# Conformer and gMLP step on eight cores: first halves of convolution tiles 4 to 7 moved within SBUF, and the layer norm behind them reordered

## The chip, the cores and the metric

The kernel runs on the 8 cores of one Trainium2 chip. Each core computes its own share (one of eight prompt sequences of 2048 positions, and 64 sample rows) and no core waits for another, but they share HBM. The metric is device time in microseconds (us) of the slowest core, the median of several runs.

## The reference

Two layers of width 1024. Layer 0 mixes tokens with a Conformer convolution module, layer 1 with a spatial-gating MLP; a SwiGLU of width 2816 follows each. The change touches the convolution module's second half and the start of the first SwiGLU:

```python
a = h @ w_pw1 + b_pw1
glu = a[..., :D] * sigmoid(a[..., D:])
conv = depthwise_conv(concat([ctx, glu]), w_dw, width=31) + b_dw
y = silu(layernorm(conv, ln_g, ln_b))     # over the 1024 channels
x = x + y @ w_pw2 + b_pw2
x = x + (silu(rms(x) @ w_gate) * (rms(x) @ w_up)) @ w_down
```

The convolution is depthwise over 31 positions; the layer norm needs the mean and the variance over all 1024 channels of a position.

## The kernel before, in words

**Tiling.** Activations lie with channels on the partitions: 8 channel tiles c of 128, and 2112 columns in five tiles t (four of 512 prompt columns, t = 4 with 64 sample columns). XT holds x in float32, HT the bf16 operand of the products.

**Convolution.** The gated rows go through a DRAM scratch `gsc` and come back as GA with 16 channels x 8 phases on the partitions, so that the depthwise convolution becomes products with small block matrices WTB. `conv(c)` on TensorE (line 537) makes 8 groups of channel tile c; ScalarE's `conv` (L961) evicts each into a staging tile STG of [128, 8, 272] float32 (`stg(c)`, line 414: two STG buffers up to c = 5, the two HT halves for c = 6 and 7), squares it (CCQ, L968, L977), and VectorE adds pairs (CCB, CCP, L1285 to L1302) for TensorE's sums over channels (`conv_stat`, L529 and L530, in PS[0] and PS[1]). Of the 272 columns the first 144 (HCS) are the first half (tiles 0, 1 and 4), the other 128 the second half (tiles 2 and 3).

**The round trip.** STG must be brought back to one channel on a partition: CH0 and CH1, [128, 8, 8, 144 or 128] float32. SP writes each STG to the DRAM scratch `csc` in two parts (`conv_out`, L1881; `conv_out_last`, L1872, for c = 7) and reads it back by halves (`conv_in`, L1896). CH0 and CH1 lie over buffers that the convolution uses, so some reads wait for its end.

**Statistics.** When the last sum is in, `conv_mean` (ScalarE, L987 and L988) copies the mean, `conv_var` (VectorE, L1320 and L1322) makes the variance, `conv_root` (ScalarE, L993 to L997) the inverse root; each value is split into three bf16 pieces packed in one row tile (`pieces`, VectorE, L1326 to L1331). The columns come in two parts, FIRST (64 columns, tile 0) and OTHERS (208, the rest). TensorE spreads the packed rows over all partitions into PSUM (`spread`, L564; `spread_mean`, `spread_root`). `hold_two` (line 568) takes two PSUM banks out of the ring for that.

**Scaling and product.** For each tile, VectorE subtracts the mean (`ln_sub`, L1341) and multiplies by the root (`ln_mul`, L1351) in steps of two channel tiles; ScalarE's `ln_silu` (L1013) writes HT; TensorE's second pointwise product (`pw2_group`, L612: several outputs at once, channel by channel; `pw2`, L628) follows, and VectorE adds the result to XT (`add_pw2`, L1379). Squares (L933), `norm_stat` (L465), `root` (L941, L945) and `norm` (L1226) make the RMS norm named "f0", and `gate_up` (L437), `gate` (L1028) and `hidden` (L1392) are the first SwiGLU's.

**What sets the order.** Each engine's instructions are an order written out by hand, at the end of its function; each waits on semaphores named by event (`n.at`). PSUM banks are taken from a ring, and a product waits until its bank's last reader is done. SP and GpSimd (POOL) only issue DMAs in this stretch, also in a written order: a wait holds everything behind it on that queue. GpSimd loads weights: w_gate (L1830) and w_up (L1832) of the first slice, into space that the convolution used. In VectorE's order tile 0's norm takes five steps, with three subtractions ahead of the second part's root pieces:

```python
pieces(RS2, RS3, FIRST, 0, 6, 7)
ln_sub(0, 0, 3)
dve.wait_ge(*n.at("la", 4, 1))
pieces(RS2, RS3, OTHERS, 1, 6, 7)
ln_mul(0, 0, 3)
ln_both(0, 3, 5)
ln_both(1, 0, 2)
```

Of the kernel before, what the change touches and what calls it, by code (L numbers as in the profile page):

```python
# [23 lines left out]
NPH = 8  # L24
# [9 lines left out]
NST = 2  # L34
# [6 lines left out]
LAST = 4  # L41
FIRST, OTHERS = slice(0, 64), slice(64, UC)
# [152 lines left out]
def build(known=None):  # L195
# [33 lines left out]
    csc = nc.dram_tensor("csc", [8, 128, NPH, UC], F32, kind="Internal").ap()  # L229
# [171 lines left out]
    def ln_steps(t):  # L401
        if t == 4:
            return [(0, 8)]
        if t == 0:
            return [(0, 2), (2, 4), (4, 6), (6, 7), (7, 8)]
        return [(c, c + 2) for c in range(0, 8, 2)]
# [24 lines left out]
    def tensor(pe):  # L431
# [136 lines left out]
        def hold_two(t):  # L568

            two = [banks.ring[(banks.turn + i) % len(banks.ring)] for i in range(2)]  # L570
            for which, before in enumerate(banks.leave(two)):
                pe.wait_ge(*n.at("free", *before))
                banks.of[("row", t, which)] = two[which]
            return {b: ("bcm" if which == 0 else "bcr", t) for which, b in enumerate(two)}

        def spread_mean(t):
            if t == 0:
                pe.wait_ge(*n.at("self"))
                pe.wait_ge(*n.at("l", 4, 0))
            elif t == 1:  # L580
                pe.wait_ge(*n.at("l", 4, 1))
            elif t == 3:
                pe.wait_ge(*n.at("lns", 2, ln_end(2)))
            spread(PS[banks.of[("row", t, 0)]], "bcm", MEAN3, t)

        def spread_root(t):
            if t == 0:
                pe.wait_ge(*n.at("l", 7, 0))
            elif t == 1:
                pe.wait_ge(*n.at("l", 7, 1))  # L590
# [235 lines left out]
        for which in range(2):  # L826
            banks.of[("row", 0, which)] = which
        spread_mean(0)
        spread_root(0)
        held = hold_two(1)  # L830
# [7 lines left out]
        banks.join({0: ("bcm", 0), 1: ("bcr", 0)})  # L838
# [4 lines left out]
        banks.join(held)  # L843
        held = hold_two(2)
# [76 lines left out]
    def scalar(act):  # L921
# [63 lines left out]
        def conv_mean():  # L985
            act.wait_ge(*n.at("cst", 7, 1))
            act.copy(out=MEAN[:], in_=PS[0][:, 0:UC]).then_inc(*n.tick("la", 0))  # L987
            act.copy(out=HIGH, in_=PS[0][:, 0:UC]).then_inc(*n.tick("la", 1))  # L988

        def conv_root(cols, part):  # L990
            if part == 0:
                act.wait_ge(*n.at("l", 2))
            act.activation(out=RS2[:, cols], in_=RS2[:, cols], func=AF.Ln, bias=EPST[:, 1:2], scale=1.0).then_inc(*n.tick("la", 2, part))  # L993
            act.wait_ge(*n.at("la", 2, part))
            act.wait_ge(*n.at("l", 3, part))
            act.activation(out=HIGH[:, cols], in_=RS2[:, cols], func=AF.Exp, scale=-0.5).then_inc(*n.tick("la", 3, part))
            act.activation(out=RS2[:, cols], in_=RS2[:, cols], func=AF.Exp, scale=-0.5).then_inc(*n.tick("la", 4, part))  # L997

        def ln_silu(t):
            if t == 0:  # L1000
                act.wait_ge(*n.at("cvo6", "both"))
            if t == 2:
                act.wait_ge(*n.at("cvl0", "both"))
                act.wait_ge(*n.at("cvl1", "both"))
# [216 lines left out]
    def vector(dve):  # L1221
# [96 lines left out]
        def conv_var():  # L1318
            dve.wait_ge(*n.at("la", 0))
            dve.tensor_tensor(out=RS2[:], in0=MEAN[:], in1=MEAN[:], op=ALU.mult).then_inc(*n.tick("l", 1))  # L1320
            dve.wait_ge(*n.at("l", 1))
            dve.tensor_tensor(out=RS2[:], in0=PS[1][:, 0:UC], in1=RS2[:], op=ALU.subtract).then_inc(*n.tick("l", 2))  # L1322

        def pieces(value, out, cols, part, low, done):

            dve.scalar_tensor_tensor(out=value[:, cols], in0=HIGH[:, cols], scalar=KEEP[:, 1:2], in1=value[:, cols],  # L1326
                                     op0=ALU.mult, op1=ALU.add).then_inc(*n.tick("l", low, part))
            dve.wait_ge(*n.at("l", low, part))
            dve.tensor_copy(out=MID[:, cols], in_=value[:, cols]).then_inc(*n.tick("l", done + 1, part))
            dve.wait_ge(*n.at("l", done + 1, part))  # L1330
            dve.scalar_tensor_tensor(out=out[:, cols], in0=MID[:, cols], scalar=KEEP[:, 2:3], in1=value[:, cols],  # L1331
                                     op0=ALU.mult, op1=ALU.add).then_inc(*n.tick("l", done, part))
# [23 lines left out]

        def ln_both(t, lo, hi):
            for i in range(lo, hi):
                ln_sub(t, i, i + 1)
                ln_mul(t, i, i + 1)  # L1360
# [144 lines left out]
        pieces(MEAN, MEAN3, FIRST, 0, 3, 4)  # L1505
        pieces(MEAN, MEAN3, OTHERS, 1, 3, 4)
        dve.wait_ge(*n.at("la", 4, 0))
        pieces(RS2, RS3, FIRST, 0, 6, 7)
        ln_sub(0, 0, 3)
        dve.wait_ge(*n.at("la", 4, 1))  # L1510
        pieces(RS2, RS3, OTHERS, 1, 6, 7)
        ln_mul(0, 0, 3)
        ln_both(0, 3, 5)
        ln_both(1, 0, 2)
        add_pw2(0, 0)
        add_pw2(0, 1)
        ln_both(1, 2, 3)
        for m in range(2, 5):
            add_pw2(0, m)
        ln_both(1, 3, 4)  # L1520
        for m in range(5, 8):
            add_pw2(0, m)
        ln_sub(4)
        ln_mul(4)
        for m in range(4):
            add_pw2(1, m)
        for i in range(4):
            ln_both(2, i, i + 1)
            add_pw2(1, 4 + i)
        add_sample(("p2", 4, 7), ("x1", 4, 7))  # L1530
        norm("f0", 0)
        for m in range(4):
# [207 lines left out]
    def gpsimd(pool):  # L1740
# [21 lines left out]

        def load_block(i):
# [63 lines left out]
        load_p(1)  # L1827
        pool.wait_ge(*n.at("cv", 7, 7))
        pool.wait_ge(*n.at("ch1_5"))
# [20 lines left out]
    def sync(sp):  # L1850
# [254 lines left out]
```

## Time and profile before

| | us |
|---|---|
| median of 3 runs | 1462.16 |
| lowest, highest of the runs | 1461.49, 1485.18 |
| profiled execution, own time | 1462.97 |
| its span (core 1, the slowest) | 1461.9 |
| spans of the eight cores | 1456.6 to 1461.9 |

| engine | busy us | share of span |
|---|---|---|
| PE (TensorE matmul) | 1409.3 | 96% |
| DVE (VectorE) | 730.3 | 50% |
| ACT (ScalarE) | 453.0 | 31% |
| POOL (GpSimd) | 49.0 | 3% |

The profile is of one execution. The span goes from the first to the last instruction of a core; the execution's own time is 1.1 us more. A timeline row gives the start, the duration, the engine, the line, what is written and read, and in brackets the idle time before and what ended it. Matmuls of one row are merged; their ends are modelled.

### The profile page before, as it was taken

To read this page: it belongs to the slowest core of one execution; us is meant where nothing else is said; L and a number is where in the kernel's file an instruction comes from. 1 tells how busy PE (TensorE), PEld (TensorE's weight loads), DVE (VectorE), ACT (ScalarE), POOL (GpSimd) and SP (SyncE) were. 2 spreads that over 40 slices of the span, in tenths; PEclk is the share of its full clock that TensorE was granted. 3 is DMA by queue.
4 is the path that set the end of the run, shared out by engine and by line. 5 is a ranking of instruction groups with operands and counts; after the bars stand their busy time and mean duration, and the time that the engine had idled before them with its cause. 6 is when DMAs were issued, how large, how long until landed. Compare 5 with 4: busy or idle time off the path is not lost.

```text
span 1461.9 us, 23406 instructions; the slowest of 8 cores (1456.6 to 1461.9 us)
## 1 busy us (share of the span) xinstructions
PE 1409.3 (96%) x8504; PEld 697.0 (48%) x8504; DVE 730.3 (50%) x1169; ACT 453.0 (31%) x679; POOL 49.0 (3%) x105
## 2 busy tenths in 40 slices
PE   5899969999999999999999999999999999999996
PEld 2366554344444444445444455544444444444554
DVE  3654368655526463144477565443624313425358
ACT  4644365641110101100446346542010111010254
POOL 0110000000000000000000000000000000000000
PEclk9999979999999999999999999999999999999998
DMA  9685799133204030213027577840313013111005
GB/s 216 129 179 160 197 244 194 24 59 59 76 1 87 2 58 15 55 33 59 1 58 137 97 126 132 151 88 0 65 24 58 15 18 70 26 33 30 1 32 207
DMA packets 58844, 117.53 MB, mean 80 GB/s; under 512 B 4479, under 2 KB 42879, under 8 KB 51022
## 3 DMA queue, kind: packets, MB, share of 16 engines
q0 software_dynamic: 12672, 67.77, 26.4%
q1 hardware_dynamic: 46062, 48.27, 11.1%
q8 instruction: 72, 1.18, 0.3%
q14 instruction: 38, 0.31, 0.1%
HBM read 161.05 MB, written 24.44 MB: 127 GB/s over the span
## 4 chain that ended last, share of the span: by engine, by line
PE 89%; DVE 4%; DMA 3%; issue 2%; ACT 2%; SPq 0%; DVEq 0%; ACTq 0%; POOLq 0%
PE ps L437 70%; PE ps L514 6%; PE ps L747 4%; PE ps L549 2%; PE ps L465 1%; DMA XT<-xt 1%; PE ps L628 1%; DMA GA<-gsc 1%; PE ps L612 1%; DVE HT L1226 1%; PE ps L449 1%; DVE CH L1341 1%; DVE YF L1734 1%; PE ps L485 1%; PE ps L773 1%
## 5 line engine op out<-in xcount | busy, mean ns | idle before, releaser
L437 PE MATMUL ps<-HT,RB 128*128 128x512 bf16 (+1 forms) x3392 | 728.8, 375 | 0.0
L437 PEld LDWEIGHTS ps<-HT,RB 128*128 128x128 bf16 x3392 | 328.4, 98 | 377.6 <-issue 0.7
L437 PE MATMUL ps<-HID,RB 128*128 128x512 bf16 (+1 forms) x1440 | 306.8, 375 | 0.3 <-DVE HID L1392 0.3
L1403 DVE TENSOR_TENSOR XT<-ps,XT 128x512 f32<-128x512 f32 (+1 forms) x328 | 218.7, 678 | 77.2 <-PE ps L437 76.4
L437 PEld LDWEIGHTS ps<-HID,RB 128*128 128x128 bf16 x1440 | 140.3, 98 | 161.8 <-issue 0.6
L1392 DVE TENSOR_TENSOR HID<-ps,SGB 128x512 bf16<-128x512 f32 (+2 forms) x114 | 64.7, 581 | 227.7 <-PE ps L437 210.1
L1392 DVE TENSOR_TENSOR HID<-ps,SG 128x512 bf16<-128x512 f32 (+1 forms) x110 | 64.0, 595 | 204.2 <-PE ps L437 172.8
L1028 ACT ACTIVATE SGB<-ps 128x512 f32<-128x512 f32 (+2 forms) x114 | 57.6, 509 | 341.0 <-PE ps L437 340.1
L1028 ACT ACTIVATE SG<-ps 128x512 f32<-128x512 f32 (+1 forms) x110 | 57.2, 521 | 336.6 <-PE ps L437 335.2
L933 ACT ACTIVATE HT<-XT 128x1024 bf16<-128x1024 f32 (+2 forms) x64 | 80.3, 1267 | 101.8 <-PE ps L437 41.4
L1226 DVE SCALAR_TENSOR_TENSOR HT<-XT,VEC,RSTD 128x512 bf16<-128x512 f32 x112 | 75.8, 747 | 44.5 <-ACT RSTD L945 44.5
L514 PE MATMUL ps<-HT,RA 128*128 128x512 bf16 x416 | 91.1, 379 | 0.0
L514 PEld LDWEIGHTS ps<-HT,RA 128*128 128x128 bf16 x416 | 40.3, 98 | 48.2
L747 PE MATMUL ps<-RB,HT 128*128 128x512 bf16 x256 | 60.5, 379 | 0.3 <-DVE HT L1436 0.3
L1256 DVE SCALAR_TENSOR_TENSOR GST<-ps,VEC,SIG 128x512 bf16<-128x512 f32 x32 | 24.0, 751 | 62.0 <-ACT SIG L952 62.0
L628 PE MATMUL ps<-HT,RP 128*128 128x512 bf16 x192 | 45.0, 391 | 3.7 <-ACT RSTD L941 1.3
L549 PE MATMUL ps<-GA,WTB 128*128 128x256 bf16 x320 | 45.1, 278 | 3.2 <-DMA GA<-gsc 2.2
L465 PE MATMUL ps<-HT,ONESM 128*128 128x512 bf16 (+1 forms) x132 | 33.2, 380 | 14.7 <-ACT HT L933 14.6
L952 ACT ACTIVATE SIG<-ps,VEC 128x512 f32<-128x512 f32 (+1 forms) x40 | 23.6, 610 | 66.0 <-PE ps L514 61.0
L747 PEld LDWEIGHTS ps<-RB,HT 128*128 128x128 bf16 x256 | 24.8, 98 | 30.7 <-issue 1.4
L1436 DVE TENSOR_TENSOR HT<-ps,U 128x512 bf16<-128x512 f32 x32 | 19.5, 683 | 31.2 <-ACT U L1073 20.9
L1446 DVE SCALAR_TENSOR_TENSOR XT<-ps,VEC,XT 128x512 f32<-128x512 f32 x32 | 23.6, 750 | 21.0 <-PE ps L437 20.9
(172 smaller groups left out, 918.2 us busy)
## 6 DMA issues: line engine op xcount, KB each, us to landing
RB<-w_in POOLq DMA_DIRECT2D x16, 1024.0 KB, 12.9
RB<-w_gate POOLq DMA_DIRECT2D x10, 1024.0 KB, 12.2
RB<-w_up POOLq DMA_DIRECT2D x10, 1024.0 KB, 12.8
RB<-w_down POOLq DMA_DIRECT2D x10, 1024.0 KB, 9.2
RB<-w_out POOLq DMA_DIRECT2D x8, 1024.0 KB, 15.1
csc<-STG SPq DMA_DIRECT2D x12, 544.0 KB, 9.4
y_p<-YF SPq DMA_DIRECT2D x6, 1024.0 KB, 4.4
CH<-csc SPq DMA_DIRECT2D x8, 576.0 KB, 7.0
```

What stands on the lines that cost most here:

```text
L437: ins = pe.matmul(PS[b][:, :cols], w, x, start=(i == 0), stop=(i == len(pairs) - 1))
L465: ins = pe.matmul(PS[b][:, :w], ONESM[:], ht(t, c), start=(c == 0), stop=(c == last))
L514: ins = pe.matmul(PS[b][:, :w], RA[W_SLOT[c]][:, i, k, :], x, start=(k == 0), stop=(k == 7))
L549: pe.matmul(o, wt[:, g % 2, s, :], ga[:, g, 4 - s:4 - s + UP].rearrange("p (a u) -> p a u", a=2), start=(s == 0), stop=(s == NSH - 1))
L628: ins = pe.matmul(PS[b][:, :w], RP[m // 2][:, k, (m % 2) * 128:(m % 2) * 128 + 128], ht(t, k), start=(k == 0), stop=(k == 7))
L747: pe.matmul(PS[b][:nb, :], ht(t, k, None, ii * 128, nb), wv[:, k, :], start=(k == 0), stop=False)
L933: act.activation(out=ht(t, c0, c1), in_=xtile(t, c0, c1), func=AF.Square).then_inc(*n.tick("sqa", site, t, c0))
L1028: act.activation(out=sg[:, :w], in_=PS[banks.of[("gm", l, s, j, t)]][:, :w], func=AF.Silu) \
L1226: dve.scalar_tensor_tensor(out=ht(t, c), in0=xtile(t, c), scalar=vcol(GAIN[site], c), in1=rstd_of(site, t), op0=ALU.mult, op1=ALU.mult).th ...
L1256: ins = dve.scalar_tensor_tensor(out=g[:, :, 64 * t:64 * t + 64], in0=a1[:].rearrange("p (q u) -> p q u", q=NPH), scalar=vcol(V_B1A, c), i ...
L1392: dve.tensor_tensor(out=HID[l][:, j, t0:t0 + w], in0=PS[banks.of[("um", l, s, j, t)]][:, :w], in1=sg[:, :w], op=ALU.mult).then_inc(*n.tick ...
L1403: dve.tensor_tensor(out=xtile(t, m), in0=PS[banks.of[("dm", l, s, t, m)]][:, :w], in1=xtile(t, m), op=ALU.add).then_inc(*n.tick("xd", l, s ...
```

## The change

- **SP and GpSimd.** Tiles 4 to 7 no longer write their first half to DRAM. Each is moved from STG to CH0 by 8 DMAs within SBUF, one for each group b, each as soon as ScalarE has evicted the group: tiles 4 and 5 on GpSimd's queue, 6 and 7 on SP's (`conv_move`). The second halves of tiles 4 to 6 are written alone (`conv_out_high`) and read back as before; that of tile 7 is moved within SBUF too. On SP, the writes of tile 4 now stand behind the load of tile 7's input (`shuffle_in(7)`) instead of ahead of it. `csc` has 7 tiles instead of 8.
- **Statistics.** Mean copy, variance, root and pieces are done for FIRST on ScalarE and VectorE as before; for OTHERS ScalarE copies both rows and GpSimd makes variance and pieces, in 12 operations on 208 columns, behind its 16 moves. ScalarE makes OTHERS' root as before.
- **VectorE's order.** Tile 0 has four steps of two channel tiles, and each subtraction stands a step ahead of its multiply. `add_pw2` of the last tile alternates with them. Norm "f0" of tile 0 is split around two adds. `ln_mul(3)` stands ahead of the first two `hidden`.
- **TensorE's order.** The four banks of tiles 0 and 1's rows are held from the start (banks 0, 1 and two more). `norm_stat("f0", 4)` stands behind the products of tile 3.
- GpSimd's load of w_gate waits for the second read into CH1, not the sixth.

The diff, cut to what the text speaks of:

```diff
 SP
+        def conv_out_high(c):
+            sp.wait_ge(*n.at("cve", c, 7))
+            sp.dma_start(out=csc[c].rearrange("(b i) q u -> (i q) b u", b=8)[:, :, HCS:UC], in_=stg(c)[:, :, HCS:UC]) \
+                .then_inc(*n.tickd(HIGH_SEM[c], c))
+        def conv_move(h, c):
+            lo, w = (0, HCS) if h == 0 else (HCS, HC)
+            for b in range(8):
+                if h == 0:
+                    sp.wait_ge(*n.at("cve", c, b))
+                sp.dma_start(out=CH[h][16 * b:16 * b + 16, c], in_=stg(c)[:, b, lo:lo + w]).then_inc(*n.tickd(f"ch{h}_{c}", b))
...
         shuffle_out(7)
-        conv_out(4, 0)
-        conv_out(4, 1)
         shuffle_in(7)
-        conv_out(5, 0)
-        conv_out(5, 1)
-        sp.wait_ge(*n.at("gso1", 7))
-        conv_in(0, 4)
-        conv_out(6, 0)
-        conv_out(6, 1)
-        conv_in(0, 5)
-        conv_out_last(0, 0)
+        conv_out_high(4)
+        conv_out_high(5)
         sp.wait_ge(*n.at("cv", 5, 7))
-        conv_in(0, 6)
-        conv_out_last(1, 0)
...
+        conv_move(0, 6)
+        conv_out_high(6)
+        sp.wait_ge(*n.at("cv", 6, 7))
+        conv_move(0, 7)
...
-        for c in range(4, 8):
+        for c in range(4, 7):
             conv_in(1, c)
+        conv_move(1, 7)
 GpSimd
+        pool.wait_ge(*n.at("gso1", 7))
+        for c in (4, 5):
+            for b in range(8):
+                pool.wait_ge(*n.at("cve", c, b))
+                pool.dma_start(out=CH[0][16 * b:16 * b + 16, c], in_=STG[c % NST][:, b, 0:HCS]).then_inc(*n.tickd(f"ch0_{c}", b))
+            n.mark((f"ch0_{c}",), (f"ch0_{c}", 7))
+        pool.wait_ge(*n.at("la", 5))
+        pool.tensor_tensor(out=RSTD[:, OTHERS], in0=MEAN[:, OTHERS], in1=MEAN[:, OTHERS], op=ALU.mult).then_inc(*n.tick("lp", "v", 0))
+        pool.wait_ge(*n.at("lp", "v", 0))
+        pool.wait_ge(*n.at("la", 7))
+        pool.tensor_tensor(out=RS2[:, OTHERS], in0=RS2[:, OTHERS], in1=RSTD[:, OTHERS], op=ALU.subtract).then_inc(*n.tick("lp", "v", 1))
+        pieces(MEAN, MEAN3, "m")
+        pool.wait_ge(*n.at("la", 4, 1))
+        pieces(RS2, RS3, "r")
 ScalarE, conv_mean and conv_root
-            act.copy(out=MEAN[:], in_=PS[0][:, 0:UC]).then_inc(*n.tick("la", 0))
-            act.copy(out=HIGH, in_=PS[0][:, 0:UC]).then_inc(*n.tick("la", 1))
+            act.copy(out=MEAN[:, FIRST], in_=PS[0][:, FIRST]).then_inc(*n.tick("la", 0))
+            act.copy(out=HIGH[:, FIRST], in_=PS[0][:, FIRST]).then_inc(*n.tick("la", 1))
+            act.copy(out=MEAN[:, OTHERS], in_=PS[0][:, OTHERS]).then_inc(*n.tick("la", 5))
+            act.copy(out=HIGH[:, OTHERS], in_=PS[0][:, OTHERS]).then_inc(*n.tick("la", 6))
...
+            if part == 0:
+                act.copy(out=RS2[:, OTHERS], in_=PS[1][:, OTHERS]).then_inc(*n.tick("la", 7))
 TensorE
         def spread_mean(t):
...
             elif t == 1:
-                pe.wait_ge(*n.at("l", 4, 1))
+                pe.wait_ge(*n.at("lp", "m", 4))
...
-        norm_stat("f0", 4)
         for m in range(8):
             pw2(3, m)
+        norm_stat("f0", 4)
         norm_stat("f0", 2)
 VectorE
+        subs(0, 0)
+        subs(0, 1)
+        muls(0, 0)
+        subs(0, 2)
+        muls(0, 1)
+        subs(0, 3)
+        muls(0, 2)
+        muls(0, 3)
+        subs(1, 0)
+        subs(1, 1)
+        muls(1, 0)
         add_pw2(0, 0)
         add_pw2(0, 1)
...
-        norm("f0", 0)
-        for m in range(4):
+        norm("f0", 0, range(0, 4))
+        add_pw2(2, 0)
+        add_pw2(2, 1)
+        norm("f0", 0, range(4, 8))
+        for m in range(2, 4):
             add_pw2(2, m)
         ln_sub(3)
         for m in range(4, 8):
             add_pw2(2, m)
-        hidden(0, 0, 0, 0)
-        hidden(0, 0, 1, 0)
         ln_mul(3)
-        hidden(0, 0, 2, 0)
-        hidden(0, 0, 3, 0)
+        for j in range(4):
+            hidden(0, 0, j, 0)
```

GpSimd's `pieces` makes each of the two fused VectorE operations in two (multiply by KEEP into RSTD, then add), and the conversion in one: five operations, each waiting for the one before.

## Rows read from the trace of the kernel before

**Rows 1.** The page: busy time by engine, and PE's busy tenths in 40 slices

```profile
PE 1409.3 (96%) x8504; PEld 697.0 (48%) x8504; DVE 730.3 (50%) x1169; ACT 453.0 (31%) x679; POOL 49.0 (3%) x105
...
PE   5899969999999999999999999999999999999996
```

**Rows 2.** Windows of core 1: us, busy (instructions) by engine, granted clock, DMA share, GB/s

```profile
200.00:250.00 50.00, 38.68 (x239) 19.27 (x238) 40.82 (x58) 28.53 (x49) 1.58 (x3) 0.81 0.98 217
250.00:300.00 50.00, 45.58 (x282) 20.90 (x281) 37.96 (x49) 27.13 (x32) 0.00 (x0) 1.00 0.23 37
```

**Rows 3.** Timeline of PE, core 1: start, us, instructions, idle before and its releaser

```profile
195.50 0.71 PE L549 MATMUL ps<-GA,WTB 128*128 128x256 bf16 x5 [2.16 <-DMA GA<-gsc]
...
197.13 1.23 PE L549 MATMUL ps<-GA,WTB 128*128 128x256 bf16 x5
...
210.91 1.01 PE L564 MATMUL ps<-HT,SELB 128*128 128x64 bf16 x16 [1.56 <-DVE HT L1331]
...
217.64 4.08 PE L612 MATMUL ps<-HT,RP 128*128 128x512 bf16 x12 [5.72 <-ACT HT L1013]
...
257.09 1.30 PE L612 MATMUL ps<-HT,RP 128*128 128x512 bf16 x4 [0.62 <-ACT HT L1013]
...
266.67 3.61 PE L628 MATMUL ps<-HT,RP 128*128 128x512 bf16 x16 [1.14 <-DVE XT L1379]
...
288.02 0.38 PE L628 MATMUL ps<-HT,RP 128*128 128x512 bf16 x1 [0.33 <-ACT HT L1013]
...
298.28 1.89 PE L628 MATMUL ps<-HT,RP 128*128 128x512 bf16 x8 [1.31 <-ACT RSTD L941]
```

**Rows 4.** Timeline of VectorE (DVE), core 1, first statistics to first multiplies

```profile
206.75 0.44 DVE L1320 TENSOR_TENSOR RS<-MEAN 128x272 f32<-128x272 f32 x1 [1.12 <-ACT MEAN L987]
...
208.53 0.43 DVE L1326 SCALAR_TENSOR_TENSOR MEAN<-HT,KEEP,MEAN 128x208 f32<-128x208 bf16 x1
...
209.79 0.28 DVE L1326 SCALAR_TENSOR_TENSOR RS<-HT,KEEP,RS 128x64 f32<-128x64 bf16 x1
...
210.72 3.48 DVE L1341 TENSOR_TENSOR CH<-CH,ps 128x1024 f32<-128x1024 f32 x3
214.12 0.43 DVE L1326 SCALAR_TENSOR_TENSOR RS<-HT,KEEP,RS 128x208 f32<-128x208 bf16 x1
...
215.38 3.48 DVE L1351 TENSOR_TENSOR CH<-CH,ps 128x1024 f32<-128x1024 f32 x3
```

**Rows 5.** Timeline of ScalarE (ACT), core 1

```profile
188.75 1.60 ACT L961 ACTIVATE HT<-ps,VEC 128x272 f32<-128x272 f32 x4
...
208.49 0.24 ACT L997 ACTIVATE RS<-RS 128x64 f32<-128x64 f32 x1
...
216.68 5.86 ACT L1013 ACTIVATE HT<-CH,VEC 128x512 bf16<-128x512 f32 x8 [5.29 <-DVE CH L1351]
...
246.78 1.52 ACT L1013 ACTIVATE HT<-CH,VEC 128x512 bf16<-128x512 f32 x2 [2.22 <-DVE CH L1351]
```

**Rows 6.** Core 6: its span, a window (columns as rows 2), its first product

```profile
core 6: 1461.7 us, clock 0.989
...
195.00:200.00 5.00, 5.00 (x78) 4.55 (x77) 3.65 (x6) 4.37 (x9) 0.00 (x0) 1.00 1.10 262
...
217.96 5.21 PE L612 MATMUL ps<-HT,RP 128*128 128x512 bf16 x12 [5.72 <-ACT HT L1013]
```

**Rows 7.** DMA issues on SP (timeline, core 1), and us to landing of the small ones

```profile
205.50 5.51 SPq L1896 DMA_DIRECT2D CH<-csc  x3
...
387.31 3.56 SPq L1976 DMA_DIRECT2D TRI<-trisc  x8
...
TRI<-trisc SPq DMA_DIRECT2D x8, 8.0 KB, 2.1
```

**Rows 8.** GpSimd (POOL), core 1: a select by form, and a DMA issue

```profile
L1841 POOL TENSOR_SCALAR_AFFINE_SELECT TRN<-ONF 128x128 f32<-128x128 f32 x1 | 0.5, 521 | 0.1
...
181.21 0.53 POOL L1761 DMA_DIRECT2D GAH<-sch  x1 [19.99 <-PE ps L553]
```

More of the change, by code:

```diff
@@ L41 @@
 LAST = 4
+HIGH_SEM = {4: "cvo0_0", 5: "cvo1_0", 6: "cvo0_1"}
 FIRST, OTHERS = slice(0, 64), slice(64, UC)
@@ L566, in spread, with hold_two @@
             ins.then_inc(*n.tick(key, t))
-        def hold_two(t):
+        def hold_two():
             two = [banks.ring[(banks.turn + i) % len(banks.ring)] for i in range(2)]
-            for which, before in enumerate(banks.leave(two)):
+            for before in banks.leave(two):
                 pe.wait_ge(*n.at("free", *before))
-                banks.of[("row", t, which)] = two[which]
-            return {b: ("bcm" if which == 0 else "bcr", t) for which, b in enumerate(two)}
+            return two
         def spread_mean(t):
@@ L579, in spread_mean @@
                 pe.wait_ge(*n.at("l", 4, 0))
+                pe.wait_ge(*n.at("la", 6))
             elif t == 1:
-                pe.wait_ge(*n.at("l", 4, 1))
+                pe.wait_ge(*n.at("lp", "m", 4))
+                pe.wait_ge(*n.at("la", 7))
             elif t == 3:
@@ L825, in tensor @@
         down0 = [RB[4][:].rearrange("p (j n) -> p j n", j=4)[:, j, :] for j in range(4)]
-        for which in range(2):
-            banks.of[("row", 0, which)] = which
+        rows = [0] + hold_two()
+        rows.insert(2, 1)
+        for i in range(4):
+            banks.of[("row", i // 2, i % 2)] = rows[i]
         spread_mean(0)
         spread_root(0)
-        held = hold_two(1)
         spread_mean(1)
@@ L837, in tensor @@
         pw2_group(0, range(4), spread_next)
-        banks.join({0: ("bcm", 0), 1: ("bcr", 0)})
+        banks.join({rows[0]: ("bcm", 0), rows[1]: ("bcr", 0)})
         for m in range(4, 8):
@@ L842, in tensor @@
         pw2_group(1, range(2), lambda k: None)
-        banks.join(held)
-        held = hold_two(2)
+        banks.join({rows[2]: ("bcm", 1), rows[3]: ("bcr", 1)})
+        for which, b in enumerate(hold_two()):
+            banks.of[("row", 2, which)] = b
         spread_mean(2)
@@ L1355, in ln_mul @@
                 n.mark(("free", "bcs"), ("lnm", 4, 0))
[L1357 to L1360, printed above, removed]
         def bias_sample(key, v):
@@ L1761, in hr_load, with pieces @@
             pool.dma_start(out=GAH[c % 3][:].rearrange("p g u b -> p (g u b)"), in_=sch[:, c, :]).then_inc(*n.tickd(f"hr{c % 3}", c))
+        def pieces(value, out, k):
+            for i, (part, keep, to) in enumerate(((HIGH, 1, value), (MID, 2, out))):
+                if i == 1:
+                    pool.tensor_copy(out=MID[:, OTHERS], in_=value[:, OTHERS]).then_inc(*n.tick("lp", k, 2))
+                    pool.wait_ge(*n.at("lp", k, 2))
+                pool.tensor_scalar(out=RSTD[:, OTHERS], in0=part[:, OTHERS], scalar1=KEEP[:, keep:keep + 1], scalar2=None,
+                                   op0=ALU.mult).then_inc(*n.tick("lp", k, 3 * i))
+                pool.wait_ge(*n.at("lp", k, 3 * i))
+                pool.tensor_tensor(out=to[:, OTHERS], in0=RSTD[:, OTHERS], in1=value[:, OTHERS], op=ALU.add) \
+                    .then_inc(*n.tick("lp", k, 3 * i + 1))
+                pool.wait_ge(*n.at("lp", k, 3 * i + 1))
         def load_block(i):
```

122 lines of the change are left out of this document (60 added, 62 removed).

## The prediction

> **What bounds the kernel now.** I read the page first: TensorE (PE) is busy for 96% of the span, and after the sixth of 40 slices (219 us) its line of tenths is nines almost to the end [rows 1]. So a change is worth what it takes out of PE's gaps, and only where PE has gaps; what happens beside a busy PE is worth nothing. The windows of two stages show where they are [rows 2]: from 200 to 250 us PE works 38.68 of 50 us at a granted clock of 0.81, from 250 to 300 us it works 45.58 of 50. That is 15.7 us of idle time, plus the clock. All the edits lie here: the end of the convolution, the layer-norm statistics, and the second pointwise product of the five tiles.
>
> Then the timeline of PE through this stretch, for the waits by name [rows 3]: 2.16 us for the input of convolution tile 7 (GA from gsc), 1.56 and 5.72 us ahead of the first product (it starts at 217.64 us), and in the stage behind it 0.62, 1.14, three times 0.33 and 1.31 us. Then VectorE's timeline [rows 4]: from 206.75 to the silu at 216.68 [rows 5] VectorE never rests, so the 5.72 us wait is VectorE's work, piece by piece. The first silu waits for VectorE's multiply, not for a DMA.
>
> Last the other cores, as the time is that of the slowest one [rows 6]. Core 6 is 0.2 us shorter than core 1, but PE has no gap from 195 to 200 us there: it reaches tile 7 later than core 1 and finds its input. Its first product starts at 217.96 us, like core 1's at 217.64. So a gain in the wait for tile 7 shortens core 1 and not core 6, and the slowest core gets only what both get.
>
> **The change part by part.** The sum is made against the profiled execution, 1462.97 us (its span 1461.9 and 1.1 around it). That execution lies 0.81 above the median of the runs, 1462.16.
>
> *Statistics of the first part ahead (64 of 272 columns; the rest on GpSimd).* Leaving VectorE's path before the first scaled chunk: the mean pieces of the other 208 columns, from 208.53 to 209.79, 1.26 us; their root pieces, from 214.12 to 215.38, 1.26 us; the third subtraction, a third of the 3.48 us at 210.72, 1.16 us, because the order is now subtract, subtract, multiply [rows 4]. The two variance operations fall from 272 to 64 columns, 0.44 to 0.28 each, 0.3 us; but with the mean pieces gone VectorE stands about 0.2 us for ScalarE's root. Sum 3.8 us. The silu moves from 216.68 to 212.9 and PE from 217.64 to 213.8. (The root's pieces now end at 209.4; three steps of 1.16 us follow.) The group of products runs as before, since the later multiplies of tile 0 move by 3 us or more too: one fewer pair of half-size steps, no third piece between.
>
> *The other 208 columns on GpSimd.* PE's second spread of the mean now stands in PE's order ahead of the first product and waits for GpSimd. It needs ScalarE's copy of the squares' row, which stands behind the root of the first part: that ended at 208.73 us [rows 5] and ends some 0.3 earlier now, and the copy takes about 0.4, so 208.8; then six GpSimd operations, then the spread, some 0.5 us (1.01 for two [rows 3]). Against PE's 213.8 this leaves 4.5 us, 0.75 for each operation. The trace has no arithmetic on GpSimd. From below: VectorE's 0.43 us for 208 columns [rows 4]. From above: the select of 128 columns took 0.521 us [rows 8], which is 0.85 for 208, and twice that, 1.7, where there are two inputs (three of the six). I take 0.6 with 0.1 between, nearest to the select without its share for two inputs: 4.2 us, and no wait. At the upper end, 3 x 1.8 + 3 x 0.95 = 8.25 us, it is 3.7 us. The five operations for the root end some 3.5 us later, and PE asks for them only after twelve products (4.08 us [rows 3]). Hidden. The trace here is silent on such operations; the Trainium skill (GPSIMD Engine Reference, section 3.1) puts a two-input add at about twice VectorE's time. An estimate by that page, doubling VectorE's durations, gives six operations of 4.9 us, 0.4 us late: the sum would be 0.4 us higher.
>
> *Moves within SBUF in place of the round trip.* A first half was written with its tile to DRAM and read back. Now each of tiles 4 to 7 takes 8 moves of 16 destination partitions, 128 runs of 576 B; tile 7's second half too. That is 40 DMAs, 16 issued by GpSimd, 24 by SP. SP's cost of an issue: eight DMAs into 16 partitions each took 3.56 us, 0.45 us each; each landed in 2.1 us but carried 8 KB [rows 7]. 24 x 0.45 = 10.8 us on SP, most of it while it waits for ScalarE's next group anyway. GpSimd's sixteen (0.53 us each [rows 8]) are over by about 191 us, 16 us ahead of its arithmetic. The runs are no more than before (1024 written or moved, 1024 written and read back for the second half), and the bytes are fewer. Three reads of second halves took 5.51 us to issue, 1.8 us for 1024 runs: this is the rate of the full queue [rows 7]. At that rate a tile's moves are done in 1.8 us, and the last of tile 7, issued at about 205, lands well before the fourth subtraction of tile 0, at 215.2 (five steps after 209.4). None of the first halves was waited for before, so this edit alone takes no wait from the pair of engines that counts. Value 0; the upper end is the second rival.
>
> What it does bring: the load of tile 7's input now goes out ahead of tile 4's writes, with 1.1 MB (128 x 8 x 272 x 4 B) less before it. I expect it in time. On core 1 that is worth 2.16 us and the clock's fall behind it: twenty matmuls of 256 columns, of which five took 0.71 us at full clock and 1.23 in its fall [rows 3]. ScalarE's chain through tile 7 is the next limit and gives back some 0.5: 3.1 us. On core 6: 0.
>
> *Subtractions a step early, add, multiply, subtract in turn.* The stage from 218 to 257 us keeps PE and VectorE both full. The new order lets VectorE do tile 2's first subtraction in a gap instead of after add 3, so tile 2's silu ends some 4 us ahead and PE's 0.62 us wait at 257.09 goes. Two adds inside the norm free banks before PE asks: the 1.14 us at 266.67 goes [rows 3].
>
> *Fourth tile's scaling ahead of the gate products.* It moves from behind two gate products into VectorE's idle time before them. ScalarE can then start tile 3's silu right behind its two gates: the three waits of 0.33 go, 1.0 us. The statistic of the sample tile, moved behind tile 3's products, no longer holds a bank that ScalarE frees only after a whole norm: the 1.31 us at 298.28 goes. What is late next there is that statistic's own root; I find 10 us of cover for it.
>
> Sum of these four waits: 0.62 + 1.14 + 1.0 + 1.31 = 4.1 us. On core 6: 3.8 + 4.1 = 7.9. On core 1: 11.0. The slowest is then core 6, 1453.8 us of span; 1462.97 - 7.9 = 1455.1 for the profiled execution, and 0.8 less for the median: **1454.3 us**.
>
> **The rivals.**
> - *GpSimd late (A).* Each operation over 0.75 us holds PE before the first product. For it: no such operation in the trace, and a select at the upper reading is 0.85. Against: it needs the dear end. With half of the 3.7 us and a little more at the root's spread, 2.4 us: 1456.7.
> - *Moves one at a time (B), the other side.* If a move holds the queue until it has landed, 2.1 us each [rows 7], then tiles 6 and 7 need 16 x 2.1 + 3.6 for two writes, from 189.3 (the first group of tile 6 is out of ScalarE, [rows 5]) to 226.5, where the fourth subtraction wants them at 215.2: 11.3 late. The second halves queue behind, 7 x 1.8 + 8 x 2.1 = 29.4, and come at 255.9, when tile 2's silu (246.78 [rows 5], then due at 243 + 11.3) wants them: 1.6 more. 1454.3 + 12.9 = 1467.2. Costs begin at 1.4 us a move, slower than before begins at 1.9. Against: full-queue reads ran at 1.8 us for a thousand runs. The Trainium skill (SBUF — State Buffer, the DMA port swizzle) says that 16 partitions reach 4 of 16 ports, 109 GB/s at most. An estimate by that page is 0.68 us for a move's 74 KB, 5.4 for a tile instead of 1.8; that is still under 1.4, but it is what speaks for B, and no run here shows it.
> - *Tile 7's input helps the slowest core too (C).* Which cores wait there differs by when their loads came. Where both late cores wait, the gain is 11.0: 1451.2.
> - *The four waits come back (D).* PE runs closer behind VectorE, and other banks are late: only 3.8 is kept: 1458.4.
>
> **How the numbers follow.** Forecast 0.48; C 0.22; A 0.13; D 0.09; B 0.08. The range goes from 1449.5 (C with a shorter half-clock stretch) to 1461.5 (A at its upper end with part of D); B is left out. A measurement of this kernel can tell about 2% from no change, 29 us; no case but a mishap outside this list gets there: faster 0.01, within 0.98, slower 0.01.
>
> **What would show it.** Right: PE's first product of the stage at about 213.8 on core 6 and 210.7 on core 1; no wait for GA; the waits at 257, 266, 288 and 298 gone. Wrong: PE waiting for GpSimd ahead of or after the twelve products (A); VectorE waiting for CH from HT or STG (B); PE waiting for banks or silus at new places (D).

## The result, and the profile of the changed kernel

| | before | after |
|---|---|---|
| median of 16 runs each, us | 1461.62 | 1457.37 |
| ratio, 95% interval | | 0.9963 [0.9954, 0.9973] |
| profiled execution, us | 1462.97 | 1458.68 |
| its slowest core | core 1, 1461.9 | core 1, 1457.6 |
| its fastest core | 1456.6 | 1446.2 |

It is 4 to 5 us faster (the medians lie 4.25 us apart, the ratio stands for 5.4). The forecast was 1454.3 us, and 1457.37 lies inside its range. The ratios, and the counts of executions below, leave out those in which one die ran at a lower clock (one of these 16 of the changed kernel). The cores say more than the median. Before, all eight lay within 5.3 us of each other; now they are spread over 11.4. The cores' list of the profiled execution (span, mean granted clock of TensorE):

```profile
core 0: 1448.0 us, clock 0.994
core 1: 1457.6 us, clock 0.990
...
core 4: 1454.6 us, clock 0.991
core 5: 1446.2 us, clock 0.993
...
core 7: 1451.3 us, clock 0.992
```

Five cores are at 1446.2 to 1450.0 us (those left out here among them), and three late ones, 1, 4 and 7, stand above them, of which the slowest is the time. It is the same in the other executions: four of fifteen ended at 1450.3 to 1452.6 us, the other eleven at 1455.4 to 1459.2. So the question is what core 1 has that core 0 has not.

The timeline of PE on core 1 answers it (columns as [rows 3]):

```profile
200.71 1.22 PE L548 MATMUL ps<-GA,WTB 128*128 128x256 bf16 x5 [7.08 <-DMA GA<-gsc]
...
203.11 1.23 PE L548 MATMUL ps<-GA,WTB 128*128 128x256 bf16 x5
...
205.96 0.71 PE L548 MATMUL ps<-GA,WTB 128*128 128x256 bf16 x5
...
211.29 0.28 PE L529 MATMUL ps<-CCP,BLK 128*128 128x272 bf16 x1
213.93 0.39 PE L563 MATMUL ps<-HT,SELB 128*128 128x64 bf16 x8 [2.36 <-DVE RS L1333]
...
218.90 0.58 PE L563 MATMUL ps<-HT,SELB 128*128 128x64 bf16 x8 [3.22 <-POOL HT L1801]
219.66 5.28 PE L612 MATMUL ps<-HT,RP 128*128 128x512 bf16 x12 [0.18 <-issue]
...
239.75 1.30 PE L612 MATMUL ps<-HT,RP 128*128 128x512 bf16 x4 [0.51 <-ACT HT L1019]
...
259.00 10.52 PE L628 MATMUL ps<-HT,RP 128*128 128x512 bf16 x48
...
271.32 13.98 PE L436 MATMUL ps<-HT,RB 128*128 128x512 bf16 x64
285.13 13.98 PE L628 MATMUL ps<-HT,RP 128*128 128x512 bf16 x64
...
300.90 11.39 PE L436 MATMUL ps<-HT,RB 128*128 128x512 bf16 x52
```

The wait for tile 7's input, 2.16 us before [rows 3], is 7.08 us now, and the first matmuls behind it run at half speed again: five took 1.23 us at 203.11 and 0.71 at 205.96. Behind that, the waits that the change was made against are gone: the bracket ahead of the first product is gone (it was 5.72 us; a spread that waits 3.22 us for GpSimd stands there instead), and so are the waits at 257, 266, 288 and 298 us. One small new wait of 0.51 us stands at 239.75. Two windows of core 1 (columns as [rows 2]) put the clock beside it:

```profile
197.00:204.00 7.00, 3.29 (x25) 2.41 (x26) 0.00 (x0) 0.98 (x2) 0.00 (x0) 0.54 1.05 241
...
250.00:300.00 50.00, 50.00 (x309) 24.08 (x308) 39.57 (x52) 25.92 (x31) 0.35 (x1) 1.00 0.18 37
```

From 197 to 204 us the granted clock is 0.54, close to the lower of its two levels (1.2 GHz), right behind the idle 7 us; from 250 to 300 us PE has no gap at all, where it worked 45.58 of 50 us before [rows 2].

The input's load is late on some cores only. The DMA issues of SP and of GpSimd on core 1, then on core 5 (start, duration of the issue, queue, line):

```profile
176.06 0.46 SPq L1918 DMA_DIRECT2D gsc<-GST  x1
...
182.04 0.36 SPq L1924 DMA_DIRECT2D GA<-gsc  x1
...
181.49 0.53 POOL L1790 DMA_DIRECT2D GAH<-sch  x1 [20.00 <-PE ps L552]
182.01 0.54 POOL L1784 DMA_DIRECT2D RP<-w_pw  x1
182.67 8.41 POOL L1874 DMA_DIRECT2D CH<-STG  x16
```

```profile
174.79 0.34 SPq L1918 DMA_DIRECT2D gsc<-GST  x1
...
179.97 0.36 SPq L1924 DMA_DIRECT2D GA<-gsc  x1
...
180.38 0.53 POOL L1790 DMA_DIRECT2D GAH<-sch  x1 [20.15 <-PE ps L552]
180.89 0.54 POOL L1784 DMA_DIRECT2D RP<-w_pw  x1
181.53 8.41 POOL L1874 DMA_DIRECT2D CH<-STG  x16
```

And how long each took to land (KB each, median us from issue to landing), core 1 first, then core 5:

```profile
CH<-STG POOLq DMA_DIRECT2D x16, 72.0 KB, 9.5
...
GA<-gsc SPq DMA_DIRECT2D x1, 544.0 KB, 18.1
RP<-w_pw POOLq DMA_DIRECT2D x1, 512.0 KB, 11.5
```

```profile
CH<-STG POOLq DMA_DIRECT2D x16, 72.0 KB, 7.3
...
GA<-gsc SPq DMA_DIRECT2D x1, 544.0 KB, 4.3
RP<-w_pw POOLq DMA_DIRECT2D x1, 512.0 KB, 8.9
```

The same load of 544 KB takes 4.3 us on core 5 and 18.1 on core 1. On core 5 SP issues it 0.9 us ahead of GpSimd's weight load RP (512 KB) and 1.6 ahead of GpSimd's 16 moves; on core 1 it is issued with RP, 0.6 ahead of the moves. So it was on all cores: those on which it went out some 0.9 us ahead of RP, and ahead of GAH too (0, 2, 3, 5 and 6), had it in 4.1 to 7.0 us; those on which RP went out within 0.11 us of it (1, 4 and 7) had it in 18.1, 15.5 and 12.8 us, and waited 7.08, 4.46 and 1.74 us. Which comes first is decided within the core. GpSimd waits for the end of tile 4's convolution and issues GAH (128 KB) 5.4 to 5.6 us after SP has issued the write of `gsc`, on every core. SP waits for that write to land (on core 1 until 181.97, by the chain), and issues the load 5.0 to 5.2 us after the write on the five quick cores and 5.8 to 6.0 us after it on the three late ones. So some 0.7 us in one write decide it.

### The profile page after: what moved, and what is told of

Read it like the earlier page. It is cut to its first block, busy times and chain, and to the rows that moved or that the text cites. A ratio compares the mean times of both kernels' runs of the same rounds, so it can differ in the third digit from the quotient of the medians.

```text
span 1457.6 us, 23471 instructions; the slowest of 8 cores (1446.2 to 1457.6 us)
## 1 busy us (share of the span) xinstructions
PE 1407.5 (97%) x8504; PEld 697.4 (48%) x8504; DVE 727.0 (50%) x1161; ACT 453.7 (31%) x682; POOL 64.9 (4%) x133
## 4 chain that ended last, share of the span: by engine, by line
PE 92%; DMA 2%; DVE 2%; ACT 1%; issue 1%; POOL 0%; SPq 0%; DVEq 0%; ACTq 0%; POOLq 0%
PE ps L436 71%; PE ps L513 6%; PE ps L747 4%; PE ps L628 2%; PE ps L464 2%; PE ps L548 2%; DMA GA<-gsc 1%; PE ps L484 1%; PE ps L612 1%; PE ps L448 1%; DMA XT<-xt 1%; DVE YF L1763 1%; PE ps L773 1%; PE ps L748 1%; PE ps L777 0%
## 5 line engine op out<-in xcount | busy, mean ns | idle before, releaser
L1448 DVE SCALAR_TENSOR_TENSOR XT<-ps,VEC,XT 128x512 f32<-128x512 f32 x32 | 23.5, 749 | 21.1 <-PE ps L436 21.0
## 6 DMA issues: line engine op xcount, KB each, us to landing
RB<-w_in POOLq DMA_DIRECT2D x16, 1024.0 KB, 11.6
```

## The experiments

Ten kernels ran on three chips: the first four on one, the next four on another, the last two on a third. The kernel before, on the same chips, took 1463.30, 1462.31 and 1461.96 us. Ratios are against it, with their 95% interval.

**First group: what makes the load late.** The theory: GpSimd's moves, issued 0.6 us behind it, crowd it. The rivals: the weight load RP, the width of the moves' destinations, the writes of SP behind it.

*Moves held until the load has landed.*

```diff
-        pool.wait_ge(*n.at("gso1", 7))
+        pool.wait_ge(*n.at("gsi1", 7))
```

> GpSimd's 16 moves of tiles 4 and 5 start only when the load of tile 7's input has landed, not when its write has. Theory (moves issued 0.6 us behind the load take its bandwidth; on cores where they came 1.56 us behind it landed in 4 to 5 us, where 0.6 to 0.75 us in 13 to 18): no core waits over 0.5 us for that load, every core's span is 1445 to 1450 us, and the time is about 1450, 7 under the changed kernel's 1457.4. Rival (the weight load of 512 KB issued beside it, or SP's own two writes behind it, crowd it): the wait stays at up to 7 us on some cores and the time at 1456 to 1459. Second rival (the moves come too late for the subtractions): all cores longer than 1450, VectorE waiting for them.

1451.88 us, 0.9922 [0.9907, 0.9937]. The cores lie at 1447.8 to 1449.8 us, and none waits for GA. Where the load is issued 0.9 us ahead of RP it lands in 4.5 or 4.6 us, elsewhere (0.4 ahead to 0.4 behind) in 9.2 to 10.6. On core 2 VectorE waits 1.06 us for one of SP's moves of tiles 6 and 7, a small wait that the changed kernel has on no core. On core 1 (landings, columns as above):

```profile
CH<-STG POOLq DMA_DIRECT2D x14, 72.0 KB, 5.0
...
GA<-gsc SPq DMA_DIRECT2D x1, 544.0 KB, 10.6
RP<-w_pw POOLq DMA_DIRECT2D x1, 512.0 KB, 10.9
```

*The weight load behind the moves.*

```diff
         hr_load(7)
-        load_p(1)
...
             n.mark((f"ch0_{c}",), (f"ch0_{c}", 7))
+        load_p(1)
```

> The 512 KB load of product weights (RP) that GpSimd issues just ahead of the moves goes behind them; the moves stay. Theory (moves crowd the load): little changes, or it gets worse, as the moves start 0.5 us earlier: one or two cores of a run still at 1454 to 1458, time 1456 to 1459. Rival (the weight load crowds it): no waits for the load, time about 1450.

1451.49 us, 0.9924 [0.9909, 0.9939]: as good, with the moves where they were. The load lands in 4.4 to 6.7 us, on one core in 8.9, and none waits. In this profile it went out ahead of GAH, the quick order, on six of the eight cores; on the two others it landed in 6.7 and 8.9 us. That no core waits in the late order either rests also on the times: all four executions lie at 1450.80 to 1452.67 us, where only four of fifteen of the changed kernel do. So the theory that the moves alone crowd it fell. Moves and weight load together are too much, and taking away either is enough, because PE comes to tile 7 some 11 us after the issue (200.71 - 7.08 - 182.04 = 11.6 on core 1 of the changed kernel).

*Moves of the same bytes into 128 partitions.* Channels of tiles 4 and 5 land in other places, so this kernel's output is not the reference's; only its time and landings are read.

```diff
-                pool.dma_start(out=CH[0][16 * b:16 * b + 16, c], in_=STG[c % NST][:, b, 0:HCS]).then_inc(*n.tickd(f"ch0_{c}", b))
+                pool.dma_start(out=CH[0][:, c, b, :], in_=STG[c % NST][:, b, 0:HCS]).then_inc(*n.tickd(f"ch0_{c}", b))
```

> GpSimd's 16 moves write 128 partitions each instead of 16: the same 128 runs of 576 B, from the same source and on the same queue, so channels of tiles 4 and 5 land in other places and these tiles' values are not the reference's. Theory (how many runs on GpSimd's queue, wherever they go): waits for the load as in the changed kernel, time 1456 to 1459. Rival (16 destination partitions make the moves slow, and they clog the engines for the load): a load that lands in 6 us or less on every core, time about 1450, and the moves themselves land in clearly less than their 7 to 10 us.

1453.58 us, 0.9929 [0.9909, 0.9949]: between. On the four cores where the load was issued behind RP it landed in 11.3 to 13.4 us, and only core 1 waited, 2.50 us:

```profile
CH<-STG POOLq DMA_DIRECT2D x16, 72.0 KB, 6.3
...
GA<-gsc SPq DMA_DIRECT2D x1, 544.0 KB, 13.4
```

The moves land in 6.3 us instead of 9.5 on core 1, and over all cores in 5.3 to 6.4 instead of 6.5 to 9.5. The Trainium skill (SBUF — State Buffer, "Door 1: The DMA port swizzle") says that a transfer's bandwidth depends on how many of 16 ports its partitions reach; by it, 16 neighbouring partitions reach 4 ports. The rows agree in direction: the narrow moves are the slower ones. The width looks like a part of the lateness and is not all of it: the late loads land in 11.3 to 13.4 us, those of the changed kernel in 12.8 to 18.1, one execution each.

*SP's writes of tile 4 held until the load has landed.*

```diff
         shuffle_in(7)
+        sp.wait_ge(*n.at("gsi1", 7))
         conv_out_high(4)
```

> SP's writes of the second halves of tiles 4 and 5 wait until the load of tile 7's input has landed; GpSimd's moves stay as they are. Theory (moves crowd the load): the load still takes 12 us or more on some cores, time 1455 to 1459. Rival (the writes crowd it): no waits, time about 1450.

1456.37 us, 0.9957 [0.9942, 0.9972]; the load landed in 13.8 us on core 1 (wait 2.68) and in 16.5 on core 3 (wait 5.58). SP's writes are not what makes it late; whether they add a little, these few cores do not show.

**Second group: the parts of the change alone.**

*The new statistics and orders, with the old round trip through DRAM.* SP's, and GpSimd's, DMAs are those of before:

```diff
-        pool.wait_ge(*n.at("gso1", 7))
-        for c in (4, 5):
-            for b in range(8):
...
-        conv_out_high(4)
-        conv_out_high(5)
+        conv_out(4, 0)
+        conv_out(4, 1)
```

> The changed kernel's statistics and orders with the old round trip of all first halves through DRAM. The prediction held that the moves alone take no wait that counts: by it VectorE finds every first half in time, the wait for tile 7's input stays at up to 2.2 us on some cores, and the time is 1451 to 1454. Rival: VectorE now asks for tile 7's first half some 5 us sooner than before (fourth step of tile 0), and the old way (write of the second part, then a read queued behind others) does not have it there: VectorE waits 2 to 5 us in that step on every core, and the time is 1454 to 1457.

1458.77 us, 0.9977 [0.9968, 0.9986]. Here the rival won, against the prediction's reading that the moves take away no wait. VectorE's timeline on core 6:

```profile
215.32 1.21 DVE L1356 TENSOR_TENSOR CH<-CH,ps 128x1024 f32<-128x1024 f32 x1
222.72 1.22 DVE L1346 TENSOR_TENSOR CH<-CH,ps 128x1024 f32<-128x1024 f32 x1 [6.20 <-DMA CH<-csc]
```

Tile 0's fourth subtraction, which needs tiles 6 and 7, comes sooner now, and on every core it waits for the read back from DRAM, 1.10 to 6.20 us. Five cores also wait for GA (1.8 to 3.3 us). The cores end at 1450.3 to 1460.5 us. The statistics themselves are as fast as in the changed kernel (8.4 to 8.8 us from the last sum to the first product). What they give is lost behind them: the kernel as a whole gains 3.4 us (2.0 to 4.7), no more than the part test below on the fourth tile gains by itself.

*The moves alone, with statistics and orders of before.*

```diff
 HIGH_SEM = {4: "cvo0_0", 5: "cvo1_0", 6: "cvo0_1"}
...
+        for c in (4, 5):
+            for b in range(8):
+                pool.wait_ge(*n.at("cve", c, b))
...
+        conv_move(0, 6)
+        conv_out_high(6)
```

> The old statistics and orders with the new moves, on GpSimd's and SP's queues as in the change. Theory (the moves with the weight load crowd the load of tile 7's input when it is issued behind them): cores where it is issued late wait 2 to 7 us, the others not at all; spans of 1456 to 1458 on most cores and 1462 to 1467 on one or two, time 1463 to 1467, not faster than before. Rival (the prediction's: the load has less before it and comes in time): all cores at 1456 to 1459, time about 1459.

Ratio 1.0010 [0.9994, 1.0025]: no gain. The seven executions that count fall into two groups: three at 1460.05 to 1461.10 us, four at 1466.43 to 1467.30. In the profiled execution, one of the second group, core 2 is at 1465.4 us and the other seven at 1454.2 to 1458.3. PE on core 2:

```profile
200.07 1.23 PE L550 MATMUL ps<-GA,WTB 128*128 128x256 bf16 x5 [6.18 <-DMA GA<-gsc]
...
222.49 1.87 PE L613 MATMUL ps<-HT,RP 128*128 128x512 bf16 x4 [5.73 <-ACT HT L1015]
```

So the lateness comes with the moves, whatever the statistics do, and the 5.73 us behind VectorE stay.

*The fourth tile's scaling and the sample tile's statistic alone.*

```diff
-        norm_stat("f0", 4)
         for m in range(8):
             pw2(3, m)
+        norm_stat("f0", 4)
...
-        hidden(0, 0, 0, 0)
-        hidden(0, 0, 1, 0)
         ln_mul(3)
-        hidden(0, 0, 2, 0)
-        hidden(0, 0, 3, 0)
+        for j in range(4):
+            hidden(0, 0, j, 0)
```

> The kernel before with one part of the change: tile 3's multiply ahead of the first two gate products on VectorE, and the sample tile's statistic behind tile 3's products on TensorE. By the idle times shown in brackets (3 x 0.33 and 1.31 us) 2.3 us go, time about 1460.5 where before has 1462 to 1463. By the starts of the rows (64 products and a statistic in 17.3 us, where 64 x 0.216 are 13.8) 3.5 us go, time about 1459. The trace decides it: tile 3's 64 products in 13.8 us.

1459.03 us, 0.9976 [0.9965, 0.9987]. PE on core 6 of this kernel, and of the kernel before:

```profile
269.70 13.99 PE L437 MATMUL ps<-HT,RB 128*128 128x512 bf16 x62
283.53 13.98 PE L628 MATMUL ps<-HT,RP 128*128 128x512 bf16 x63
...
299.30 10.96 PE L437 MATMUL ps<-HT,RB 128*128 128x512 bf16 x49
```

```profile
271.93 13.99 PE L437 MATMUL ps<-HT,RB 128*128 128x512 bf16 x64
...
305.03 5.34 PE L437 MATMUL ps<-HT,RB 128*128 128x512 bf16 x24
```

From the start of the first gate products to that of the next it is 299.30 - 269.70 = 29.6 us, against 305.03 - 271.93 = 33.1: 3.5 us, where the brackets of before add up to 2.3 (three of 0.33 and one of 1.30). The starts of the rows are measured and the ends of matmuls are modelled. The missing 1.2 us over four waits fit a modelled end that reaches some 0.3 us into each wait, so many short brackets tell less than the waits cost.

**Third step: a version without the late load, and two terms by themselves.**

*Both GpSimd's moves and the weight load behind the input (called the best version below).*

```diff
         hr_load(7)
-        load_p(1)
-        pool.wait_ge(*n.at("gso1", 7))
+        pool.wait_ge(*n.at("gsi1", 7))
...
             n.mark((f"ch0_{c}",), (f"ch0_{c}", 7))
+        load_p(1)
```

> Both the 16 moves and the 512 KB weight load wait until tile 7's input has landed. Theory (each adds to the load's time, and either alone already keeps it under the 11 to 12 us that TensorE gives it): the load lands in 4 to 6 us on every core, no wait for it, and the time is that of the kernels with one of them out of the way, 1450.5 to 1452. Rival (the weights of the second product now come too late, 9 us after about 191): TensorE waits for RP ahead of the first product and the time is above 1453.

1450.32 us, 0.9917 [0.9904, 0.9931]: faster than the kernel before and the changed one, with the cores at 1446.1 to 1449.2 us. It is not shown to be faster than the kernels that hold only one of the two (0.9922 and 0.9924, the intervals overlap). The load lands in 4.5 to 7.0 us. On core 0, where it went out 0.5 us behind GAH, the late order, the landings are:

```profile
CH<-STG POOLq DMA_DIRECT2D x16, 72.0 KB, 3.7
...
GA<-gsc SPq DMA_DIRECT2D x1, 544.0 KB, 6.3
...
RP<-w_pw POOLq DMA_DIRECT2D x1, 512.0 KB, 8.2
```

The weights, issued 193 to 198 us into the span instead of 181 to 184, are still in time, since the product waits for the statistics.

*The kernel before, its weight load held alone.*

```diff
+        pool.wait_ge(*n.at("gsi1", 7))
```

> The kernel before, with only this changed: the 512 KB weight load that GpSimd issues beside the load of tile 7's input waits until that input has landed. Theory (the weight load is one of the things that hold the input up; 1.1 MB of tile 4's writes are another): the input lands in 8 to 10 us instead of 10.5 to 13, the waits of up to 2.2 us are gone, and the slowest core gains 1 to 2 us: 1460 to 1461.5 where before has 1462.3. Rival (the writes ahead of it are all that counts there): landing and time unchanged.

1460.33 us, 0.9987 [0.9977, 0.9996]. In the kernel before, the weight load was a part of what made the input late: the input lands in 6.9 to 8.6 us instead of 10.5 to 13.1, and no core waits for it. It is worth 1.9 us (0.6 to 3.4).

*The best version, with the 208 columns' arithmetic on VectorE* instead of GpSimd, ahead of the first subtraction:

```diff
+        dve.wait_ge(*n.at("la", 6))
+        rest(MEAN, MEAN3, "m")
+        dve.wait_ge(*n.at("la", 4, 1))
+        rest(RS2, RS3, "r")
...
-        pieces(MEAN, MEAN3, "m")
-        pool.wait_ge(*n.at("la", 4, 1))
-        pieces(RS2, RS3, "r")
```

> The kernel with both loads out of the way (1450.3 us), with the variance and the pieces of the other 208 columns done by VectorE again, behind the first part's pieces and ahead of the first subtraction, instead of by GpSimd. By the durations of before (two variance operations of 0.44, two times three pieces of 1.26 us) and a wait of some 0.5 us for ScalarE's root, the first product comes 3 to 4 us later and nothing is won back: 1453.3 to 1454.5. Rival (TensorE stood waiting for GpSimd anyway, 3.2 us ahead of its third spread, so GpSimd's slower arithmetic already cost what VectorE's would): within 1 us of 1450.3.

1453.50 us, 0.9948 [0.9935, 0.9961]: 3.2 us over the best version by the medians, 4.5 by the ratios, as the two ran on different chips. The traces give it more directly. Its eight operations on VectorE run from 207.59 to 211.22 us (core 1), where the first subtraction starts, 3.6 us; and from the last sum to the first product it is 11.4 us (11.8 on two cores) instead of the best version's 8.5 (8.8 on two), so 2.9 us of them come back there.

## Why the prediction was right or wrong

**The time.** The median is 3.1 us over the forecast, and that it is so near is partly luck. One step, in the part on the moves, went the wrong way: without it the same change takes some 1450.3 us, 7 us less. The rest gave more than was counted, and made up for a part of it.

**"I expect it in time": this failed.** The load of tile 7's input was expected sooner, for 3.1 us of gain on core 1. It came later, for a loss: the last sum of the statistics starts at 211.29 us, some 5.4 us behind that of before. From GAH's issue to that sum it takes 21.0 or 21.1 us on every core that does not wait for the load, before and after; on core 1 it was 24.7 before (181.21 [rows 8] to 205.90) and is 29.8 now. So the load cost 3.7 us there before, a little more than the 3.1 that the prediction gave it, and costs 8.8 now, the wait of 7.08 us and the half clock behind it. The step counted what SP no longer puts ahead of the load, 1.1 MB, and left out what GpSimd puts beside it: its order of DMAs was costed as time on GpSimd (0.53 us an issue) and the moves as a rate, but not against the one load with a deadline. What the runs showed in its place: the load lands in 4.1 to 7.0 us when it is issued 0.9 us ahead of the weights. In the late order it lands in 9.2 to 10.6 us beside the weights alone (moves held), in 6.7 and 8.9 beside the moves alone (weights later), and in 12.8 to 18.1 beside both (changed kernel). The 11.6 us until PE wants it lie between. GAH stands ahead of the load in nearly all the late cases too and was never moved by itself; with GAH alone ahead, weights and moves held, the load landed in 6.3 us (best version, core 0). So it is not enough by itself, but its share is open. The Trainium skill (DMA: Bandwidth & Descriptors, "Issuing engines are not separate DMA queues") says that DMAs started by ScalarE, SyncE or GpSimd all run on the same 16 DMA engines and interleave. The 4.3 against 18.1 us of SP's load beside GpSimd's DMAs agree with that.

The direct test of this step is the best version, which is the changed kernel with the load kept free: 1450.32 us, 4.0 under the forecast. About 1 of these 4 us lies in the other terms, taken one by one below. The other 3 are mainly the load, as far as the runs show: the sum gave it nothing on the core that it took for the slowest, but the slowest core of the kernel before was one that lost 3.7 us to it, and holding the weights alone gives 1.9 us (0.6 to 3.4). How much of them is the granted clock of the stage behind is open. (The sum itself is 0.2 us off: core 6's 1453.8 us and the 1.1 around it are 1454.9, not 1455.1.)

- **Statistics first, 3.8 us.** On core 1 the last sum started at 205.90 us before and the first product at 217.64 [rows 3], 11.7 us; now it is 219.66 - 211.29 = 8.4. That is 3.4 us, on cores 0 and 6 3.3. The bulk was right. The test on VectorE prices GpSimd's share at 2.9 in this stretch.
- **GpSimd, no wait.** The six operations took 4.8 us (213.89 to 218.65 on core 1), not 4.2: the operations take 0.65 us on average instead of 0.6, as the multiply with a bf16 input takes 0.80 to 0.86, more than the two-input operations (0.62), and the gaps are 0.17 instead of 0.1. It is just enough: by these rows the spread delays PE by 0.3 us at most. Rival A did not come to pass beyond that. The prediction's other estimate, 4.9 us by doubling VectorE's durations, met the sum but not its parts: 0.62 is 1.4 times VectorE's 0.43, and the multiply is nearly twice it. GpSimd's timeline on core 1:

```profile
213.89 0.62 POOL L1880 TENSOR_TENSOR RS<-RS,RSTD 128x208 f32<-128x208 f32 x1 [0.98 <-ACT RS L1002]
214.76 0.86 POOL L1798 TENSOR_SCALAR RSTD<-HT,KEEP 128x208 f32<-128x208 bf16 x1 [0.25 <-POOL RS L1880]
215.78 0.63 POOL L1801 TENSOR_TENSOR MEAN<-RSTD,MEAN 128x208 f32<-128x208 f32 x1 [0.15 <-POOL RSTD L1798]
216.55 0.36 POOL L1796 CAST HT<-MEAN 128x208 bf16<-128x208 f32 x1
```

- **Moves, value 0.** The moves alone give no gain (the second part test, in which the late load stands against them), as the prediction put it; as an account of the whole it was wrong: without them VectorE waits 1.1 to 6.2 us for the read back, so they are what lets the 3.8 us count. "None of the first halves was waited for before" holds for the old order, but for one core: on core 4 VectorE waited 1.63 us for a read back ahead of the last subtraction of tile 0. Rival B, moves one at a time, did not come to pass: VectorE waits for no move in the changed kernel. It named the wrong victim; the moves hurt another load.
- **Four waits, 4.1 us.** All four went. PE on core 1 of the kernel before, the rows that the readings start from:

```profile
205.90 0.28 PE L530 MATMUL ps<-CCP,BLK 128*128 128x272 bf16 x1
...
226.11 8.22 PE L628 MATMUL ps<-HT,RP 128*128 128x512 bf16 x32
...
239.08 11.20 PE L628 MATMUL ps<-HT,RP 128*128 128x512 bf16 x48
...
272.08 14.00 PE L437 MATMUL ps<-HT,RB 128*128 128x512 bf16 x64
```

From the first product to the gate products it is 271.32 - 219.66 = 51.66 us on core 1 instead of 54.44: 2.8, where 0.62 + 1.14 = 1.8 was counted. Rows of 32 and 48 products that took 8.22 and 11.20 us take 7.07 and 10.52, at the full granted clock, while the new 0.51 us wait takes some back. That clock is not shown to be the change's: with the old orders and only the weights held, the same rows on core 1 take 7.07 and 10.52 us too, and this stretch takes 51.7 to 53.3 us in the three experiments with its old order, against 53.8 to 54.8 in the profile of before. Against those three the best version, with 49.8 to 50.9 us, gains some 2, as counted. From there to the next gate products it is 29.6 instead of 33.1: 3.5, where 2.3 was counted, by the reading of the third part test. So 3.3 + 2 + 3.5 = 8.8 us stand against the 7.9 of the sum.

With 3.4 + 2.8 + 3.5 = 9.7 us gained and 5.4 lost on core 1, its span fell by 4.3 us, 1461.9 to 1457.6. On core 0, which has the load in time, it fell by 8.6 (1456.6 to 1448.0). Core 6 fell by 12.6 (1461.7 to 1449.1), where 7.9 was forecast; but it had come to the end of tile 4's convolution, by its GAH issue, at 185.22 us before and at 181.67 now, so some 3.5 us lie ahead of the change, and 9.1 are the change's. Core 6 found its input in time in [rows 6] because the load landed in 10.8 us there, against 13.1 on core 1; it was as long as core 1 because it came to this stretch 4 us later, the load's issue included. The prediction took that one execution's core, late for a reason ahead of the change, for the slowest core in general.

**The rivals.** C (the slowest cores gain at tile 7 too) gave 1451.2 us for the kernel; four of the fifteen executions are there, and the best version is close to it. D did not come to pass: PE has no gap from 250 to 300 us. The one new wait of PE behind ScalarE is 0.51 us. The first product was forecast at 213.8 us on core 6 and came at 211.14, only because the core was 3.5 us earlier ahead of the change; on core 1 at 210.7, and came at 219.66.

**What stays open.** Why the load is slowed by so much more than its share of bytes. In the 8 us behind its issue core 1's DMAs moved 94 GB/s (from 182 us) and core 5's 198 (from 180 us), with nearly the same work issued. In what order a DMA engine serves its queues, and what share GAH has, no run here took apart.

## What to carry to other kernels

When a change puts new DMAs on one queue, list every load on the other queues that is issued within a few us of them and has a deadline, and make the bulk wait until that load has landed: here one semaphore's name was worth 0.4% (0.9963 to 0.9922). On several cores a load that is late on one of them only is the time, so read the landing on each core, not the page's median (6.6 us here, with 18.1 among its eight). And measure a chain of short waits from row start to row start rather than by adding its brackets.

## What was not expected of the hardware

- GpSimd on 208 columns: 0.62 us for a two-input float32 operation (VectorE 0.38 in the last experiment), 0.36 for the conversion (VectorE 0.27), but 0.80 to 0.86 for a one-input multiply whose input is bf16.
- A load of 544 KB took 4.1 to 18.1 us in one execution, with a difference of under 1 us in the times and order of issue.
- Moves of 72 KB within SBUF landed in 6.5 to 9.5 us into 16 partitions (medians of the eight cores) and in 5.3 to 6.4 into 128 beside the same loads, and into 16 partitions in 3.7 to 6.8 where the weight load stood behind them and the input's load had landed.
